# Extra products on TensorE, into an unread bank, ahead of 21 seven-product units

## The chip, the cores and the metric

One core of one Trainium2 chip runs the whole program. The metric is the device time in microseconds (us) of one execution. The kernel before took 2302.98 us (median of 3 runs, 2296.51 to 2308.91).

## What is computed

A sequence of 512 tokens of width 1024 goes through three residual blocks with a gated feed-forward network (FFN), a recurrent token mixer, two more mixers and two cross-attentions. Four of its stages are the first ("up") matrix products of the FFNs, which is where the change sits:

```python
def swiglu_ffn(x, w_in, w_out):
    gate, up = jnp.split(x @ w_in, 2, axis=-1)
    return (jax.nn.silu(gate) * up) @ w_out

def conv_ffn(x, w_up, conv_w, conv_b, w_down):
    up = x @ w_up
    a, g = up[..., :D_FF_2], up[..., D_FF_2:]
    g = causal_dwconv(g, conv_w) + conv_b
    return (jax.nn.gelu(g) * a) @ w_down
```

`swiglu_ffn` runs twice (up phases 0 and 1), `conv_ffn` twice (up phases 2 and 3). The first product is 512 x 1024 by 1024 x 5632, all in float32.

## The kernel before, in words

**Precision.** Each float32 operand is split into a high and a low part of type float32r (`w_hi`, `w_lo` for weights, `u_hi`, `u_lo` for activations). A product of two operands is three matmuls on TensorE: high by high, low by high, high by low. One call of `mm` with float32r operands is one MATMUL record in the trace (and one LDWEIGHTS record, PEld); one with plain float32 operands is two of each.

**Phases and units.** `PHASES` (L38) lists 20 phases. Each is cut into units of 128 x 2048 weights, which SyncE loads into one of four slots of `raw` (L456, it waits until the unit four back is used up); ScalarE makes `w_hi` from it (L1283) and VectorE makes `w_lo` (L1841). An up phase has 22 units (u = 0 to 21). A unit yields 256 columns of the result for the 512 tokens.

**Seven-product units.** From u = 3 of each up phase on (`FIRST`, L27) a unit is not done as eight block products, but as seven, in the manner of Strassen and Winograd, with sums of weight blocks (`s23`, `s4`) and of activation blocks (`t_hi`, `t_lo`) that VectorE, GpSimd and ScalarE prepare. One block product is `product` (L622): 4 steps of 128 rows by three matmuls, so 12 matmuls of 128 x 256 at L628. A unit issues 7 of them, 84 matmuls. `seven_unit` (L646) writes to three banks of PSUM, b, b + 1 and b + 2, where b is 0 for even and 4 for odd u (`up_bank`, L361); banks 3 and 7 stay empty in these units. ScalarE and VectorE copy the partial results out and release TensorE through the semaphores `copied` and `results`.

**Order.** TensorE's program is written out by hand. In `seven_unit` it waits for the split weights (`w_split`, L654) and for the banks (`bank_wait`, L655); then come the first product (A11 B11), the second, the fourth product of the unit before (`fourth_product`, L638), and the others, each behind its waits. After unit 21 the down phase begins: matmuls of 128 x 512 at L757, and the last fourth product among them (L776).

**Other lines that are named.** L611: the feature tiles, units of eight products (128 x 256 and 128 x 512). L722: token tiles of 128 x 256. L745: transposes of 128 x 128. L919 and L926: plain float32 products of 128 x 128 and 128 x 512. L846: `warm`, plain float32 products of `ones` by `ones` at the kernel's start, 19 calls.

Of the kernel before, what the change touches and what calls it, by code (L numbers as in the profile page):

```python
# [4 lines left out]
P = 128  # L5
T = 512
# [20 lines left out]
FIRST = {0: 3, 1: 3, 2: 3, "c": 4, 3: 3}  # L27
SEVEN1 = KF
ORDER = (0, 1, 2, "c", 3)
NAME = {0: "up0", 1: "up1", 2: "up2", "c": "cin", 3: "up3"}  # L30
UP_GEN = {0: "start", 1: "mixout", 2: "wo0", "c": "down2", 3: "wo1"}
TH = {f: n for n, f in enumerate(ORDER)}
SEVENS = {f: range(FIRST[f], 12 if f == "c" else SEVEN1) for f in ORDER}
NTH_SEVEN = {fu: n for n, fu in enumerate((f, u) for f in ORDER for u in SEVENS[f])}

# [37 lines left out]
def build(nc, a):  # L73
# [5 lines left out]
    with ctx:  # L79
# [5 lines left out]
        def at(name, shape, dt, off):  # L85
            return nc.alloc_sbuf_tensor_at(name, shape, dt, offset=BASE + int(off))
# [8 lines left out]
        u_hi = at("u_hi", [P, KD, T], f32r, X0 + 16 * KB + 192)  # L95
# [4 lines left out]
        w_hi = at("w_hi", [P, SLOTS, FULL], f32r, X0 + 80 * KB + 512)  # L100
        C0 = X0 + 112 * KB + 512
        ident = at("ident", [P, P], f32, C0)
        ones = at("ones", [P, P], f32, C0 + 512)
# [122 lines left out]
        bank = ctx.enter_context(nc.psum_tensor("bank", [P, 8, T], f32))  # L226
# [79 lines left out]
        def gemm_at(name, u, m=1):  # L306
            return 2 * (IN0[name] + u) + m + 1
# [11 lines left out]
        def freed(name, u):  # L319

            kind, n = name.rstrip("0123"), int(name[-1]) if name[-1].isdigit() else 0
            if kind == "up":
                return ffn_banks, KF * n + u + 1
            if kind == "mixin":
                if u < 6:
                    return SIG["hgrn_input"], u + 1
                if u < 8:
                    return SIG["mconv_done"], 2 * u - 10
                if u < 10:
                    return SIG["mlstm_v"], u - 7  # L330
                if u == 10:
                    return SIG["mlstm_gate"], 1
                return (SIG["hgate_in"], u - 10) if u < 13 else (SIG["mgate_raw"], 1)
            if kind == "ab":
                return (SIG["pool_in"], SIG["sgu_v"], SIG["sgu_u"])[u // 2], u % 2 + 1
            if kind == "kv":
                return SIG["mem_low"], 8 * n + u + 1
            return (SIG["c_product"], u + 1) if u < 8 else (SIG["c_y"], u - 7)
# [12 lines left out]
        def is_seven(f, u):  # L351
            return u in SEVENS[f]

        def unit_of(g):

            for f in ORDER:
                if is_seven(f, g - U0[NAME[f]]):
                    return NTH_SEVEN[f, g - U0[NAME[f]]]
            return None

        def up_bank(f, u):  # L361

            if u < FIRST[f]:
                return 4 if u == 3 else 2 * (u % 2)
            return 4 * (u % 2)

        def hidden_at(f, u):

            return freed(NAME[f], u)

# [8 lines left out]
        def first_of_run(f, u):  # L379
            return not is_seven(f, u - 1)  # L380
# [8 lines left out]
        def copied_at(f, u, which):  # L389

            return copied, 3 * NTH_SEVEN[f, u] + ["A11 B11", "S1 T1", "U"].index(which) + 1
# [18 lines left out]
        def block_b(t, k, n):  # L410

            return t[:, 4 * k:4 * k + 4, n * 256:n * 256 + 256]
# [122 lines left out]
        def _(gp):  # L535
# [5 lines left out]
            def rest_weight_sums(f, u):  # L541

                j, w = NTH_SEVEN[f, u], raw[:, (U0[NAME[f]] + u) % SLOTS, :]
                s2, s4 = s23_raw[:, j % 2, 0:QS], s4_raw[:, j % 2, :]
                gp.wait_ge(first_sum, j + 1)
                at = list(SEVENS[f]).index(u)
                if at >= 2:
                    gp.wait_ge(gemm_done, gemm_at(NAME[f], SEVENS[f][at - 2], 0))
                G.tensor_tensor(s2, w[:, 2 * QS:3 * QS], w[:, 0:QS], ALU.subtract).then_inc(second_sum, 1)  # L549
# [42 lines left out]
        def _(pe):  # L592
            mm = nc.tensor.matmul
            def parts_of(name):

                hi, lo = (u_hi, u_lo) if name in NAME.values() else (s_hi, s_lo) if name in ("mixin", "ab") else (a_hi, a_lo)
                return (w_hi, hi), (w_lo, hi), (w_hi, lo)

            def bank_wait(name, u):

                if u >= 2:
                    pe.wait_ge(*freed(name, u - 2))
# [19 lines left out]
            def product(b, weights, c0, moving, first):  # L622


                (w, low), (m_high, m_low) = weights, moving
                for k in range(KD // 2):
                    for i, (st, mv) in enumerate(((w, m_high), (low, m_high), (w, m_low))):
                        done = mm(bank[:, b, 0:256], st[:, c0 + k * P:c0 + k * P + P], mv[:, k, :],  # L628
                                  start=(first and k == 0 and i == 0), stop=(k == KD // 2 - 1 and i == 2), skip_group_check=True)
                return done  # L630

            def b_block(k, n):
                return block_b(u_hi, k, n), block_b(u_lo, k, n)

            def t_block(n):
                return t_hi[:, n - 1, :, :], t_lo[:, n - 1, :, :]

            def fourth_product(f, u):  # L638

                s, b = (U0[NAME[f]] + u) % SLOTS, up_bank(f, u)  # L640
                if u == FIRST[f]:
                    pe.wait_ge(t_split, 4 * TH[f] + 4)
                pe.wait_ge(*c22_at(f, u))
                product(b, (w_hi[:, s, :], w_lo[:, s, :]), 3 * QS, t_block(4), False).then_inc(gemm_done, 1)

            def seven_unit(f, u):  # L646
                name = NAME[f]
                j, s, b = NTH_SEVEN[f, u], (U0[name] + u) % SLOTS, up_bank(f, u)
                w = w_hi[:, s, :], w_lo[:, s, :]
                s23 = s23_hi[:, j % 2, :], s23_lo[:, j % 2, :]  # L650
                s4 = s4_hi[:, j % 2, :], s4_lo[:, j % 2, :]
                run_starts = first_of_run(f, u)

                pe.wait_ge(w_split, U0[name] + u + 1)  # L654
                bank_wait(name, u)  # L655
                if u == FIRST[f]:
                    pe.wait_ge(t2_sum, TH[f] + 1)
                product(b, w, 0, b_block(0, 0), True).then_inc(product_done, 1)
                if u == FIRST[f]:
                    pe.wait_ge(t_split, 4 * TH[f] + 1)  # L660
                product(b + 1, w, 2 * QS, t_block(1), True).then_inc(product_done, 1)
                if run_starts:
                    product(b + 2, w, QS, b_block(1, 0), True).then_inc(product_done, 1)
                else:
                    fourth_product(f, u - 1)
                pe.wait_ge(s_split, j + 1)
                if u == FIRST[f]:
                    pe.wait_ge(t_split, 4 * TH[f] + 2)
                pe.wait_ge(*copied_at(f, u, "A11 B11"))
                product(b, s23, 0, t_block(2), False).then_inc(product_done, 1)  # L670
                pe.wait_ge(*copied_at(f, u, "S1 T1"))
                product(b + 1, s4, 0, b_block(1, 1), False).then_inc(product_done, 1)
                if not run_starts:
                    product(b + 2, w, QS, b_block(1, 0), True).then_inc(product_done, 1)
                if u == FIRST[f]:
                    pe.wait_ge(t_split, 4 * TH[f] + 3)
                pe.wait_ge(*copied_at(f, u, "U"))
                product(b, s23, QS, t_block(3), False).then_inc(gemm_done, 1)

            def up_units(f):  # L680

                name = NAME[f]
                for u in range(2, UNITS[name]):
                    if is_seven(f, u):
                        seven_unit(f, u)
                        continue
                    pe.wait_ge(w_split, U0[name] + u + 1)
                    bank_wait(name, u)
                    if u == 3:
                        pe.wait_ge(t2_sum, TH[f] + 1)  # L690
                    for m in range(2):
                        feature_tile(name, u, m, slice(0, T), up_bank(f, u)).then_inc(gemm_done, 1)
# [2002 lines left out]
```

## Time and profile before

| what | value |
|---|---|
| runs of the kernel | 2296.51, 2302.98 and 2308.91 us (median 2302.98) |
| profiled execution, first to last instruction (span) | 2300.6 us |
| PE busy | 2282.9 us (99%), 15278 matmuls |
| VectorE, ScalarE, GpSimd busy | 1544.7, 1021.5, 353.4 us |
| DMA | 238.83 MB, mean 104 GB/s |

The page gives the profiled execution by its span alone, which lies 2.4 us under the median of the three runs. PE stands for TensorE's matmuls. A matmul's own record lasts longer than its place in the stream, because matmuls are pipelined; the pace of a stream is read from the start of one matmul to the start of the next, or from the length of a piece of the chain divided by its count.

### The profile page before, as it was taken

To read this page: it belongs to the slowest core of one execution; us is meant where nothing else is said; L and a number is where in the kernel's file an instruction comes from. 1 tells how busy PE (TensorE), PEld (TensorE's weight loads), DVE (VectorE), ACT (ScalarE), POOL (GpSimd) and SP (SyncE) were. 2 spreads that over 40 slices of the span, in tenths; PEclk is the share of its full clock that TensorE was granted. 3 is DMA by queue.
4 is the path that set the end of the run, shared out by engine and by line. 5 is a ranking of instruction groups with operands and counts; after the bars stand their busy time and mean duration, and the time that the engine had idled before them with its cause. 6 is when DMAs were issued, how large, how long until landed. Compare 5 with 4: busy or idle time off the path is not lost.

```text
span 2300.6 us, 35526 instructions
## 1 busy us (share of the span) xinstructions
PE 2282.9 (99%) x15278; PEld 2089.5 (91%) x15278; DVE 1544.7 (67%) x1752; ACT 1021.5 (44%) x1283; POOL 353.4 (15%) x222
## 2 busy tenths in 40 slices
PE   9999999999999999999999999999999999999998
PEld 8999889898799998898988999988998988999987
DVE  7777436574587773356746999835886656999835
ACT  5554335455555552333442455532453433555521
POOL 2332000230123320001000322100230000322100
PEclk9999999999999999999999999999999999999999
DMA  4323323212133333142521233232323522222331
GB/s 171 106 99 109 128 73 138 74 37 92 37 110 111 111 111 119 60 184 73 183 75 63 101 111 107 99 125 74 110 93 128 201 74 74 92 102 102 129 109 56
DMA packets 34732, 238.83 MB, mean 104 GB/s; under 512 B 4108, under 2 KB 4492, under 8 KB 6800
## 3 DMA queue, kind: packets, MB, share of 16 engines
q1 hardware_dynamic: 34432, 236.56, 29.0%
q8 instruction: 120, 1.97, 0.3%
q14 instruction: 36, 0.29, 0.0%
q10 hardware_dynamic: 144, 0.00, 0.0%
HBM read 234.46 MB, written 2.10 MB: 103 GB/s over the span
## 4 chain that ended last, share of the span: by engine, by line
PE 93%; DVE 5%; issue 1%; ACT 1%; DMA 1%; POOL 0%; DVEq 0%; SPq 0%
PE bank L628 33%; PE bank L757 29%; PE bank L611 15%; PE bank L722 4%; PE bank L1109 4%; PE bank L745 1%; PE bank L963 1%; PE bank L1137 1%; PE bank L1158 1%; DVE s_lo L1957 1%; DMA raw<-w_full 1%; DVE t_lo L1970 1%; DVE w_lo L1841 0%; PE bank L895 0%; PE bank L905 0%
## 5 line engine op out<-in xcount | busy, mean ns | idle before, releaser
L1841 DVE TENSOR_TENSOR w_lo<-raw,w_hi 128x2048 fp32r<-128x2048 f32 x207 | 477.4, 2307 | 366.5 <-ACT w_hi L1283 310.4
L1283 ACT ACTIVATE w_hi<-raw 128x2048 fp32r<-128x2048 f32 x207 | 395.0, 1908 | 328.3 <-DMA raw<-w_full 321.0
L757 PE MATMUL bank<-w_hi,h_hi 128*128 128x512 f32 x692 | 269.8, 390 | 0.0
L757 PE MATMUL bank<-w_hi,h_lo 128*128 128x512 f32 x692 | 269.3, 389 | 0.0
L757 PE MATMUL bank<-w_lo,h_hi 128*128 128x512 f32 x692 | 269.3, 389 | 0.0
L549 POOL TENSOR_TENSOR s_raw<-raw 128x512 f32<-128x512 f32 x84 | 118.5, 1410 | 550.4 <-PE bank L628 422.1
L628 PE MATMUL bank<-t_hi,w_hi 128*128 128x256 f32 x672 | 188.4, 280 | 3.2 <-DVE ch_late L1993 2.4
L628 PE MATMUL bank<-u_hi,w_hi 128*128 128x256 f32 x672 | 188.4, 280 | 3.1 <-DVE h L2040 2.9
L628 PE MATMUL bank<-t_hi,s_hi 128*128 128x256 f32 x672 | 188.3, 280 | 0.1
L628 PE MATMUL bank<-t_hi,w_lo 128*128 128x256 f32 x672 | 187.9, 280 | 0.0
L628 PE MATMUL bank<-t_lo,w_hi 128*128 128x256 f32 x672 | 187.9, 280 | 0.0
L628 PE MATMUL bank<-u_hi,w_lo 128*128 128x256 f32 x672 | 187.9, 280 | 0.0
L628 PE MATMUL bank<-u_lo,w_hi 128*128 128x256 f32 x672 | 187.9, 280 | 0.0
L628 PE MATMUL bank<-t_hi,s_lo 128*128 128x256 f32 x672 | 187.8, 280 | 0.0
L628 PE MATMUL bank<-t_lo,s_hi 128*128 128x256 f32 x672 | 187.8, 280 | 0.0
L757 PEld LDWEIGHTS bank<-w_lo,h_hi 128*128 128x128 f32 x692 | 129.9, 188 | 26.7
L757 PEld LDWEIGHTS bank<-w_hi,h_hi 128*128 128x128 f32 x692 | 129.9, 188 | 26.7
L757 PEld LDWEIGHTS bank<-w_hi,h_lo 128*128 128x128 f32 x692 | 129.9, 188 | 26.6
L551 POOL TENSOR_TENSOR s_raw<-raw,s_raw 128x512 f32<-128x512 f32 x84 | 131.8, 1569 | 6.6
L628 PEld LDWEIGHTS bank<-t_hi,w_hi 128*128 128x128 f32 x672 | 127.9, 190 | 4.4 <-DVE ch_late L1993 2.7
L628 PEld LDWEIGHTS bank<-u_hi,w_hi 128*128 128x128 f32 x672 | 127.9, 190 | 4.2 <-DVE w_lo L1841 2.9
L611 PE MATMUL bank<-u_hi,w_hi 128*128 128x256 f32 (+1 forms) x416 | 128.4, 309 | 0.8 <-DVE u_lo L1916 0.5
(385 smaller groups left out, 6093.5 us busy)
## 6 DMA issues: line engine op xcount, KB each, us to landing
raw<-w_full SPq DMA_DIRECT2D x207, 1024.0 KB, 4.9
rows_ab<-rows SPq DMA_DIRECT2D x8, 1024.0 KB, 6.9
x<-x SPq DMA_DIRECT2D x4, 512.0 KB, 4.7
mem_raw<-mem SPq DMA_DIRECT2D x2, 1024.0 KB, 8.5
out<-x SPq DMA_DIRECT2D x3, 512.0 KB, 2.6
raw<-w_full SPq DMA_DIRECT2D x2, 512.0 KB, 7.2
ab_rows<-ab_rows SPq DMA_DIRECT2D x1, 768.0 KB, 6.5
wg_raw<-w_gates SPq DMA_DIRECT2D x1, 512.0 KB, 7.3
```

What stands on the lines that cost most here:

```text
L549: G.tensor_tensor(s2, w[:, 2 * QS:3 * QS], w[:, 0:QS], ALU.subtract).then_inc(second_sum, 1)
L551: G.tensor_tensor(s4, w[:, QS:2 * QS], s2, ALU.subtract).then_inc(rest_sums, 1)
L611: last = mm(bank[:, b + m, cols], w[:, s, c0:c0 + P], act_in[:, k, cols], start=(k == 0 and j == 0), stop=(k == KD - 1 and j == 2))
L628: done = mm(bank[:, b, 0:256], st[:, c0 + k * P:c0 + k * P + P], mv[:, k, :], start=(first and k == 0 and i == 0), stop=(k == KD // 2 - 1 ...
L722: last = mm(bank[:, b, c0:c0 + 256], act_in[:, k, tok(t)], w[:, s, k * 256:k * 256 + 256], start=(k == 0 and j == 0), stop=(k == KD - 1 an ...
L745: last = nc.tensor.transpose(pair(b)[:, k, :], src[:, row, k * P:(k + 1) * P], ident[:, :])
L757: done = mm(bank[:, 2 * t + n, :], act_in[:, k, tok(t)], w[:, s, c0:c0 + T], start=(first and r == 0 and j == 0), stop=(last and r == 1 an ...
L963: last = mm(level_bank(l)[:, h * NT + n, :], both, later, start=True, stop=True)
L1109: last = mm(bank[:, b + m, 0:MEM], *ops, start=(k == 0 and j == 0), stop=(k == KD - 1 and j == 2))
L1137: last = mm(bank[:, b + t // 2, (t % 2) * MEM:(t % 2) * MEM + MEM], q[:, 2 * (h % 2) + d, tok(t)], k[:, 2 * h + d, :], start=(d == 0 and i ...
L1283: S.activation(w_hi[:, u % SLOTS, :], raw[:, u % SLOTS, :], ACT.Copy).then_inc(w_hi_done, 1)
L1841: V.tensor_tensor(w_lo[:, u % SLOTS, :], raw[:, u % SLOTS, :], w_hi[:, u % SLOTS, :], ALU.subtract).then_inc(w_split, 1)
```

## The change

A table names, for 21 pairs of up phase and unit, a kind of extra product and a count or a width. In `seven_unit` the extra products stand behind the waits and ahead of the first product of the unit. They write to bank b + 3, which nothing reads, and they raise no semaphore.

```diff
@@ -27,6 +27,10 @@
+BETWEEN = {(0, 7): ("wide", 1), (0, 9): ("wide", 2), (0, 11): ("wide", 3), (0, 13): ("wide", 4), (0, 16): ("const", 1),
+           (1, 7): ("const", 1), (1, 10): (240, 1), (1, 13): (248, 1), (1, 16): ("wide", 1), (1, 18): ("weights", 1),
+           (2, 7): ("const", 1), (2, 9): (240, 1), (2, 11): (248, 1), (2, 13): (192, 1), (2, 15): (128, 1), (2, 17): ("weights", 2),
+           (3, 7): ("plain", 1), (3, 10): ("plain", 4), (3, 12): ("wide", 1), (3, 14): ("weights", 1), (3, 17): ("weights", 4)}
@@ -643,6 +647,21 @@
+            def between(f, u, s, b):
+
+                kind, n = BETWEEN.get((f, u), ("", 0))
+                for _ in range(n if isinstance(kind, str) else 1):
+                    if kind == "const":
+                        mm(bank[:, b, 0:P], ones[:, :], ones[:, :], start=True, stop=True, skip_group_check=True)
+                    elif kind == "wide":
+                        mm(bank[:, b, :], w_hi[:, s, 0:P], u_hi[:, 0, :], start=True, stop=True, skip_group_check=True)
+                    elif kind == "plain":
+                        mm(bank[:, b, :], w_hi[:, s, 0:P], w_hi[:, s, 0:T], start=True, stop=True, skip_group_check=True)
+                    elif kind == "weights":
+                        mm(bank[:, b, :], u_hi[:, 0, 0:P], w_hi[:, s, 0:T], start=True, stop=True, skip_group_check=True)
+                if isinstance(kind, int):
+                    mm(bank[:, b, 0:kind], w_hi[:, s, 0:P], u_hi[:, 0, 0:kind], start=True, stop=True, skip_group_check=True)
+
             def seven_unit(f, u):
@@ -655,6 +674,7 @@
                 bank_wait(name, u)
                 if u == FIRST[f]:
                     pe.wait_ge(t2_sum, TH[f] + 1)
+                between(f, u, s, b + 3)
                 product(b, w, 0, b_block(0, 0), True).then_inc(product_done, 1)
```

Here P is 128 and T is 512, so "wide", "plain" and "weights" are 512 columns wide, "const" is 128 columns of plain float32, and a number is the width itself. In the table stand 25 products of 512 columns ("wide" 12, "weights" 8, "plain" 5), 3 of "const", and 6 narrow ones (240 and 248 twice each, 192, 128).

## Rows read from the trace of the kernel before

**Rows 1.** The page: span, busy time, and TensorE's granted clock in 40 slices.

```profile
span 2300.6 us, 35526 instructions
...
PE 2282.9 (99%) x15278; PEld 2089.5 (91%) x15278; DVE 1544.7 (67%) x1752; ACT 1021.5 (44%) x1283; POOL 353.4 (15%) x222
...
PEclk9999999999999999999999999999999999999999
```

**Rows 2.** Waits of PE, longest first (us in total, times, longest).

```profile
PE bank L628 <- DVE h L2040: 2.9, 4, 1.0
PE bank L628 <- DVE ch_late L1993: 2.4, 1, 2.4
```

**Rows 3.** The chain in order of time (start us, length us, what): longest pieces.

```profile
81.70 154.29 PE bank L628 x1308
...
710.51 148.50 PE bank L628 x1308
...
1334.91 154.29 PE bank L628 x1308
...
2017.91 154.29 PE bank L628 x1308
```

**Rows 4.** Stretches of those pieces: us, busy (count), PEclk, DMA share, GB/s.

```profile
82.00:235.90 153.90, 153.90 (x1309) 153.90 (x1308) 109.34 (x154) 77.51 (x109) 43.36 (x28) 1.00 0.32 110
710.90:858.90 148.00, 148.00 (x1308) 148.00 (x1307) 109.07 (x154) 77.23 (x109) 43.38 (x28) 1.00 0.33 115
1335.20:1489.10 153.90, 153.90 (x1309) 153.90 (x1308) 138.75 (x184) 86.37 (x125) 36.34 (x28) 1.00 0.31 110
```

**Rows 5.** Line 628 in up phase 0, from 82 us (durations min/median/max ns).

```profile
L628 PE MATMUL bank<-t_hi,s_hi x128: 281/281/359, 81.7 to 235.5; 128*128 128x256 f32 x128
```

**Rows 6.** The same in up phase 1, from 711 us.

```profile
L628 PE MATMUL bank<-t_hi,s_hi x127: 276/276/285, 710.9 to 858.5; 128*128 128x256 f32 x127
```

**Rows 7.** The chain: 512 columns, plain float32 of 128 and 512, transposes.

```profile
240.17 103.37 PE bank L757 x456
...
394.84 3.57 PE bank L919 x32
...
409.72 3.43 PE bank L926 x8
...
1252.34 1.75 PE bank L745 x16
```

**Rows 8.** Line 846 (`ones` by `ones`, 19 calls).

```profile
L846 PE MATMUL bank<-ones x38: 275/275/579, 1.1 to 12.8; 128*128 128x128 f32 x38
```

**Rows 9.** SyncE's waits (us in total, times, longest).

```profile
SPq L456 <- PE bank L628: 818.1, 84, 12.8
```

**Rows 10.** The chain: shorter pieces of line 628 early in the up phases.

```profile
48.61 17.70 PE bank L628 x156
70.50 11.17 PE bank L628 x96
...
677.94 8.18 PE bank L628 x72
...
699.33 11.16 PE bank L628 x96
...
1326.16 8.75 PE bank L628 x72
...
2009.16 8.75 PE bank L628 x72
```

**Rows 11.** The chain: 256 columns right behind 512 columns or plain float32.

```profile
238.75 1.41 PE bank L628 x12
...
398.41 11.31 PE bank L722 x96
...
861.75 1.41 PE bank L628 x12
...
1491.97 1.41 PE bank L628 x12
...
2174.97 1.41 PE bank L628 x12
```

## The prediction, made before the changed kernel ran

> **What bounds the kernel now.** First the page: TensorE is busy 99% of 2300.6 us, VectorE 67%, and the granted clock stands at its upper level in all 40 slices [rows 1]. Then the waits of PE: the longest entries are 2.9 us and 2.4 us in total [rows 2]. So whatever lengthens TensorE's stream lengthens the kernel, and idle time that could swallow it is a few microseconds, none of it in the stretches that the change touches: each up phase ends in one unbroken piece of 1308 matmuls of 128 x 256 [rows 3], with PE busy throughout [rows 4].
>
> The third view is the one that decides. Those four pieces hold the same 1308 matmuls, yet three take 154.29 us and that of up phase 1 takes 148.50 us [rows 3]: 117.96 ns against 113.53 ns from one matmul to the next, 4.43 ns apart. Granted clock and DMA traffic do not explain it: the clock is 1.00 in both and the DMA rate is no lower where the matmuls are faster (115 against 110 GB/s) [rows 4]. Nor do a few stalls: the matmuls of one group have a median of 281 ns in the slow piece with a minimum of 281, and 276 with a minimum of 276 in the fast one [rows 5, 6]. So line 628 has two paces, and a stream that has taken one keeps it for 150 us. Pieces that follow a pause or a change of width take either. The short ones early in phases 0 and 1 are fast: 17.70 us over 156 and 8.18 over 72 make 113.5 and 113.6 ns, and the 96s (11.17 and 11.16 us), which hold a pause of some 0.4 us, fit the fast pace too; those of phases 2 and 3 (8.75 us over 72, 121.5 ns with a pause inside) are slow [rows 10]. Behind 512 columns or plain float32, 256 columns ran slow each time shown: 1.41 us over 12 is 117.5 ns, 11.31 over 96 is 117.8 [rows 11].
>
> **What the change adds.** It removes and moves nothing; no DMA, wait or semaphore is added. It adds TensorE work at 21 places behind satisfied waits, so its own time lies wholly on the path.
>
> - 25 products of 512 columns. Matmuls of that width go at 103.37 us / 456 = 227 ns [rows 7]; I take 0.23 us, since a lone one between 256s breaks a settled stream. 25 x 0.23 = 5.75 us.
> - 3 plain float32 products of 128 columns. 19 calls left 38 records [rows 8], so each is two records; such records go at 3.57 / 32 = 0.112 us [rows 7]. 3 x 2 x 0.112 = 0.67 us.
> - 6 narrow float32r products (1296 columns in all). No row shows this type under 256 columns. Lower bound: one pass each at the pace of 128-column transposes, 1.75 / 16 = 0.109 us [rows 7], 0.65 us in all. Upper bound: treated as plain float32, where four products of 512 columns (two records each) took 3.43 us [rows 7], 1.67 ns per column, 2.17 us in all. I take 0.65, as the nearest rows are the single-record float32r products of 256 columns.
>
> Sum: 7.1 us, up to 8.6. What is late by it: ScalarE's and VectorE's copies follow the products, and the reloads wait for TensorE anyway (SyncE waited 818.1 us for line 628) [rows 9]. Their work beside the stream (109 and 78 us in 154; 139 and 86 in phase 2) [rows 4] leaves cover, so nothing else grows.
>
> **The second term is the pace.** Each place is a change of width, type or source inside the stream, and such changes are where the trace shows the pace chosen anew. From the first place (u = 7) to the end of a phase lie 15 units of 84 matmuls; at 4.43 ns that is 0.372 us per unit, 5.58 us per phase, 22.3 us for four. Bounds: no gain or loss at all if the pace is kept; -16.7 us if phases 0, 2 and 3 all turn fast (3 x 5.58) and phase 1 stays; +5.6 us if phase 1 turns slow and the others stay. What I take: the pace is drawn anew at each place, and about a third of the units come out fast. In the up phases 5 of the 10 pieces in [rows 3, 10] were fast; behind another width or type none of the five in [rows 11]. A third lies between, nearer to the slow end, since every place is such a change of width or type. Then phase 1 loses 5.58 and all phases together gain 22.3 / 3 = 7.4.
>
> Sum: +7.1 + 5.6 - 7.4 = +5.3 us. Against the profiled execution that is 2300.6 + 5.3 = 2305.9; that span lies 2.4 us below the median of the runs, so for the measured time 2302.98 + 5.3, which is **2308 us**, +0.2%. The runs, 2296.51, 2302.98 and 2308.91, stand 6.5 and 5.9 us apart, about one phase's 5.79 (154.29 - 148.50) [rows 3]; I read that as an estimate that the number of fast phases differs from run to run, so the median may move by one such step.
>
> **The rivals.**
>
> *Only the cost counts (25%).* The pace is left as it was at the start of each phase, or the difference of paces has a cause that the products do not touch. For it: a pace held over 1308 matmuls through all the waits of 15 units [rows 3]. Against it: pieces before and behind a disturbance differ (phase 0 fast over 156 and 96, then slow over 1308) [rows 3, 10]. Time: 2302.98 + 7.1 = 2310, to 2311.6 with the dear narrow products. [...]
>
> *Every place ends slow (20%), slower than before.* The products act like the 512 columns and plain float32 of [rows 11]: whatever the pace before, 256 columns behind them run slow. Then phase 1 loses its pace at its first place (u = 7, a plain float32 product) and nothing is won: 2302.98 + 7.1 + 5.6 = 2315.7, to 2317.2, or +0.55 to +0.62%. It decides once fewer than about one unit in twenty is fast (the bound of +0.5%, 2314.5, leaves 1.2 us, which is 3 units of 60).
>
> *Most places end fast (13%).* With three quarters of the units fast the gain is 16.7: 2302.98 + 7.1 + 5.6 - 16.7 = 2299; with all of them, 2293.4. For it: the fast pieces in [rows 10] after short pauses; against it [rows 11].
>
> The forecast itself has 42%. That the products are dropped can hardly be: the program is written instruction by instruction.
>
> **How the numbers follow.** About 0.5% is what a measurement of this kernel can tell from no change: below 2291.5 or above 2314.5. Slower: two thirds of the rival "every place ends slow" (0.14) and a little of the others, 0.16. Faster would need nearly all units fast and a run with a faster start: 0.04. Same: 0.80. The range takes in most of the rivals on both sides: from 2297 (four fifths of the units fast, 2302.98 + 12.7 - 17.9 = 2297.8) to 2317 (all slow with dear narrow products).
>
> **What would show it.** In the changed trace: 37 more matmul records than 15278 if the narrow products are one record each, 43 if two. Between the first matmul of an extra product and the next of the unit, about 0.23 us per wide product, 0.22 per "const" and 0.11 to 0.42 per narrow one. The stretches between two places show line 628 at a median of 276 or 281 ns, and the pace changes at the places rather than elsewhere; "only the cost counts" is right if phase 1 stays at 276 and the others at 281 from end to end; "every place ends slow" if all stretches behind u = 7 are at 281. The prediction is wrong if a third pace appears, if PE gets idle time at the places (some 0.2 us at each would add 4 us), or if the time moves in a phase that the change does not touch.

## The result and the profile after

The changed kernel took 2307.8 us (median of 20 runs, 2302.95 to 2310.14). The kernel before, in 20 runs beside it, took 2299.65 us (2289.45 to 2310.05). The ratio is 1.0033, with a 95% interval of 1.002 to 1.0046. Two things are to be seen already: the change costs a third of a per cent, and the runs of the changed kernel spread over 7 us where those of the kernel before spread over 21.

The page of the changed kernel (the run of 2305.23 us) has 37 more matmuls than [rows 1], 15315, so each narrow product is one record and each "const" two:

```profile
span 2303.4 us, 35600 instructions
...
PE 2284.5 (99%) x15315; PEld 2090.0 (91%) x15315; DVE 1542.3 (67%) x1752; ACT 1022.1 (44%) x1283; POOL 352.3 (15%) x222
```

The waits of PE are still small (the longest entry is 3.2 us in total), none at the places. The chain in order of time (start, length, what) now shows each long piece of [rows 3] cut at the places. `product` has moved to line 632. These are the pieces of line 632 from the last 48 matmuls of unit 6 to the end of each up phase; the extra products stand in the gaps between them:

```profile
81.19 5.71 PE bank L632 x48
87.11 19.79 PE bank L632 x168
107.36 19.79 PE bank L632 x168
127.84 19.05 PE bank L632 x168
147.82 28.57 PE bank L632 x252
176.60 57.14 PE bank L632 x504
...
708.12 5.89 PE bank L632 x48
714.24 29.68 PE bank L632 x252
744.03 28.59 PE bank L632 x252
772.73 29.68 PE bank L632 x252
802.65 19.79 PE bank L632 x168
822.67 39.57 PE bank L632 x336
...
1338.21 5.70 PE bank L632 x48
1344.13 19.06 PE bank L632 x168
1363.30 19.79 PE bank L632 x168
1383.21 19.79 PE bank L632 x168
1403.08 19.81 PE bank L632 x168
1422.95 19.84 PE bank L632 x168
1443.25 47.62 PE bank L632 x420
...
2020.84 5.89 PE bank L632 x48
2026.95 29.68 PE bank L632 x252
2057.54 19.79 PE bank L632 x168
2077.56 19.05 PE bank L632 x168
2096.84 29.68 PE bank L632 x252
2127.45 47.60 PE bank L632 x420
```

(The four groups are phases 0 to 3.) Two readings come out of these lines.

First, the pace. 168 matmuls take 19.79 to 19.84 us (117.8 to 118.1 ns each) or 19.05 to 19.06 us (113.4 ns), and nothing between: the two paces of [rows 3], and the pace changes at the places. In phase 0 one "wide" leaves the stream slow, two leave it slow, three turn it fast (127.84), four leave it fast, and so does "const". In phase 1 the product of 240 columns turns it fast (744.03) and that of 248 slow again (772.73). In phase 2 the same 240 turns a fast stream slow (1363.30).

Second, the products' own time is the gap between the end of one piece and the start of the next. Ahead of 127.84 it is 127.84 - 107.36 - 19.79 = 0.69 us for three "wide"; ahead of 744.03 it is 744.03 - 714.24 - 29.68 = 0.11 for 240 columns; ahead of 176.60, 0.21 for "const". The six narrow ones have gaps of 0.06 (128 columns) to 0.12 us, 0.59 us together. All 21 gaps add up to 2.50, 0.92, 1.05 and 2.52 us by phase, 6.99 us in all.

The four pieces of [rows 3] together took 611.37 us. From their first matmul to their last, places included, the same matmuls now take 613.54 us: 6.99 us of own time, less 4.8 us for the pace. In the changed trace 28 of the 60 units behind the first places are fast, against the 15 of phase 1 before; 13 units at 0.372 us are the 4.8. The rest of the 2.8 us between the two spans (0.6 us) lies outside them.

### The profile page after: what moved, and what is told of

Read it like the earlier page. It is cut to its first block, busy times and chain, and to the rows that moved or that the text cites. A ratio compares the mean times of both kernels' runs of the same rounds, so it can differ in the third digit from the quotient of the medians.

```text
span 2303.4 us, 35600 instructions
## 1 busy us (share of the span) xinstructions
PE 2284.5 (99%) x15315; PEld 2090.0 (91%) x15315; DVE 1542.3 (67%) x1752; ACT 1022.1 (44%) x1283; POOL 352.3 (15%) x222
## 4 chain that ended last, share of the span: by engine, by line
PE 90%; DVE 6%; issue 2%; POOL 1%; ACT 1%; DMA 0%; DVEq 0%; SPq 0%; ACTq 0%; POOLq 0%
PE bank L632 30%; PE bank L777 29%; PE bank L615 15%; PE bank L1129 4%; PE bank L742 4%; PE bank L765 1%; PE bank L983 1%; PE bank L1157 1%; PE bank L1178 1%; DVE w_lo L1861 1%; DVE s_lo L1977 1%; DVE t_lo L1990 1%; DVE s_lo L1978 1%; POOL s_raw L555 0%; ACT w_hi L1303 0%
```

## The experiments

All of them keep the code of `between` and put another table in the place of its own (the third also lets a place hold several kinds). None changes what is computed; the extra results go unread. Where the table is one line, `product` stands at line 629. Each is compared with the kernel before, run on the same chip. An all-slow kernel without extra products is put at 2308.2 us in what follows: the profiled span of before, 2300.6, plus 1.8 us that a run takes beyond its span (2305.23 - 2303.4 after), plus 5.8 us for its one fast phase.

### Two "weights" ahead of unit 7

```diff
+BETWEEN = {(f, 7): ("weights", 2) for f in range(4)}
```

> Two products of the kind "weights" ahead of unit 7 of each up phase, and no other extra product. Own cost 8 x 0.23 = 1.8 us. Theory A (two paces, and the kind of the extra product decides which one follows): in the trace after, the slow stream of phase 2 turned fast behind this kind, so all four phases run at 113.5 ns from unit 7 to their end, a fast median of 276 ns in all four; against the kernel before, where on average something like one or two of four phases are fast, that is some 10 us less, about 2290 us, and the runs spread little. Theory B (two paces, drawn by lot at any disturbance): one to three of the four phases fast, about 2301 us, with a spread as wide as before. Theory C (only the products' own time counts): paces as without them, before + 1.8 us.

Measured: 2292.99 us (2286.79 to 2304.76), ratio 0.9979 [0.9959, 0.9998]. The extra work made the kernel a little faster. The profiled run was one of 2304.76 us; in its chain one phase is fast and three are slow:

```profile
88.27 148.40 PE bank L629 x1260
...
718.57 142.82 PE bank L629 x1260
```

1260 matmuls, all that follow the place, take 148.40 or 142.82 us: 5.58 us per phase, as the prediction had it. A as stated falls (this kind left three slow streams slow), and so does C (before + 1.8 us). B isn't excluded by this run, though its time, 2301, was missed. The runs lie some 5.6 us apart in groups, with four of the ten near 2287 to 2289.5, where 2308.2 + 1.8 - 22.3 = 2287.7 stands for four fast phases.

### Four "plain" ahead of unit 7

```diff
+BETWEEN = {(f, 7): ("plain", 4) for f in range(4)}
```

> Four products of the kind "plain" ahead of unit 7 of each up phase, and no other extra product. Own cost 16 x 0.23 = 3.7 us. Theory A (the kind decides): in the trace after, the stream of phase 3 stayed slow behind this kind, so all four phases run at 117.9 ns (median 281 ns) from unit 7 on; the time is that of an all-slow kernel and the cost, about 2308 + 3.7 = 2312 us, with little spread. Theory B (by lot): one to three phases fast, 2299.7 + 3.7 = about 2303 us. Theory C (own time only): before + 3.7 us and the spread of before.

Measured: 2311.89 us, all four runs between 2311.34 and 2312.55; ratio 1.006 [1.0037, 1.0083]. All four pieces of 1260 are slow, also that of phase 0, whose stream had come fast (48 matmuls in 5.70 us) from the last pause:

```profile
82.03 5.70 PE bank L629 x48
88.65 148.40 PE bank L629 x1260
```

This is what A expected, and B and C are out: 16 products with 3.7 us of their own cost some 14 us, since every run lost the phases that a run of before has fast. It also confirms the level of the all-slow kernel: 2311.89 - 3.7 = 2308.2.

### All extra products at the end of each phase

```diff
+BETWEEN = {(0, 21): (("wide", 10), ("const", 1)), (1, 21): (("const", 1), (240, 1), (248, 1), ("wide", 1), ("weights", 1)),
+           (2, 21): (("const", 1), (240, 1), (248, 1), (192, 1), (128, 1), ("weights", 2)),
+           (3, 21): (("plain", 5), ("wide", 1), ("weights", 5))}
```

> All the extra products of the change, of the same kinds and in the same phases, but all ahead of unit 21, the last of each phase, so that at most 84 matmuls of a phase follow them. This leaves their own time and takes their power over the pace away. Theories A and B: the paces up to unit 21 are those of the kernel before, so the time is before + 7.1 us with the wide spread of the kernel before (some 20 us from the fastest to the slowest run), and the trace shows each phase in one pace from its last pause to unit 21. Theory C: the same time as the changed kernel and its narrow spread (7 us). A price per place rather than per product would show as less than 7 us, since there are 4 places in place of 21.

Measured: 2304.78 us, 2294.17 to 2310.99, ratio 1.0022 [1.0003, 1.0042], so 1 to 10 us more than before, and 17 us from the fastest run to the slowest. The same work without its hold on the pace gives a like time and the wide spread back. `product` is at line 631 here:

```profile
81.89 138.98 PE bank L631 x1224
...
708.00 144.40 PE bank L631 x1224
```

Phase 0 stayed fast and phase 1 slow up to unit 21, as their last pause left them. The four gaps ahead of unit 21 come to 7.17 us: there is no price per place.

### The changed kernel once more

No edit.

> The changed kernel once more, unaltered, for a second trace of the same 21 places. Theory A (the kind of product, and the pace it meets, decide what follows): at each place where the pace met is the same as in the first trace, the pace behind it is the same too. Theory B (by lot): about 9 of the 21 places differ. Under both the records of the extra products are the same, the narrow ones one record each.

Measured: 2308.18 us, one run. In phase 2 the stream met the first places in the other pace than in the trace above:

```profile
1346.04 19.79 PE bank L632 x168
1365.94 19.06 PE bank L632 x168
1385.11 19.79 PE bank L632 x168
```

Here "const" met a slow stream and kept it slow; 240 columns turned it fast, 248 slow. At the 18 places that met the same pace in both traces, the pace behind them was the same in all 18; only the first three of phase 2 differ. So it is no lot at each place. The total of fast units was 28 in both traces, and the four pieces were as long to 0.3 us; the 3.0 us between the two spans (2303.4 and 2306.4) lie in other stages, in small pieces, and their cause is open.

### Four "plain", then one "wide"

```diff
+BETWEEN = {(f, u): kind for f in range(4) for u, kind in ((7, ("plain", 4)), (9, ("wide", 1)))}
```

> In every up phase four "plain" products ahead of unit 7 (which left the stream slow from either pace in all phases so far) and one "wide" ahead of unit 9 (which, 168 matmuls behind four "plain", turned the stream fast in both traces of the changed kernel, in phase 3). An all-slow kernel without extra products is near 2308 us (the profiled run of before, 2300.6 + 1.8 around the span, and 5.8 for its fast phase). Theory A (product and met pace decide, in any phase): fast from unit 9 in all four phases, 13 units x 0.372 x 4 = 19.3 us less, 20 products x 0.23 = 4.6 us more: about 2293.5 us, with a spread of 1 to 2 us as behind four "plain" alone. Theory A2 (the place in the phase, its slot or bank, decides too): some phases stay slow, in every run the same ones: a narrow spread at 2293.5 + 4.84 per slow phase, at most 2312.8. Theory B (by lot): a spread as wide as before around 2303 us.

Measured: 2298.89 us (2293.09 to 2305.99), ratio 1.0012 [0.9989, 1.0035], no difference. All phases were slow behind the "plain" products, and three of four fast behind the "wide" (123.77 us over 1092); phase 0 stayed slow (128.62). The spread is too wide for A and for A2: what four "plain" leave is always slow, and yet not always the same.

### One product of 248 columns, then one of 240

```diff
+BETWEEN = {(f, u): kind for f in range(4) for u, kind in ((7, (248, 1)), (9, (240, 1)))}
```

> In every up phase one product of 248 columns ahead of unit 7 (which left the stream slow from either pace in both traces of the changed kernel) and one of 240 columns ahead of unit 9 (which turned the pace over whenever it was met: slow to fast three times, fast to slow once). Theory A: fast from unit 9 in all four phases: 2308 + 8 x 0.11 - 19.3 = about 2290 us, with a narrow spread. Theory A2 (place decides too): a narrow spread, 4.84 us more per phase that stays slow, at most 2309. Theory B (by lot): near 2299 us and as wide as before.

Measured: 2293.95 us (2288.5 to 2300.49), ratio 0.9986 [0.9963, 1.001], unclear. Phases 0 to 2 did as expected. In phase 3 the 248 columns met a slow stream and turned it fast, and 240 turned that slow:

```profile
2017.91 19.06 PE bank L629 x168
2037.07 128.62 PE bank L629 x1092
```

### One product of 240 columns

```diff
+BETWEEN = {(f, 7): (240, 1) for f in range(4)}
```

> One product of 240 columns ahead of unit 7 of each up phase, no other; own cost 4 x 0.11 = 0.4 us. Theory A (this kind turns the pace over, whichever it meets): phases that come fast from the last pause turn slow and the others fast, so the spread stays as wide as before, and the median goes to about 2308 + 0.4 - 2.2 x 5.6 = 2296 us if on average 1.8 of four phases come fast before. In the trace each phase has the other pace behind unit 7 than ahead of it. Theory B (by lot): some phases keep their pace. Theory C (own time only): all keep it, before + 0.4 us.

Measured: 2303.54 us (2293.99 to 2309.64), ratio 1.0025 [1.0003, 1.0048]. Phases 0 and 2 went from slow to fast, phase 3 from fast to slow; phase 1, slow, stayed slow. One exception is enough to refute "turns whatever it meets", and all phases keeping their pace (C) is refuted by the other three. One product of 0.11 us moved its phase by 5.58 us either way.

### One, two and three "wide"

```diff
+BETWEEN = {(f, u): ("wide", n) for f in range(4) for u, n in ((7, 1), (9, 2), (11, 3))}
```

> The first three places of phase 0 (one "wide" ahead of unit 7, two ahead of unit 9, three ahead of unit 11) in all four phases and no others. In both traces of the changed kernel phase 0 left them slow, slow and fast. Theory A: the same in all phases: 2308 + 24 x 0.23 - 11 units x 0.372 x 4 = 2308 + 5.5 - 16.4 = about 2297 us with a narrow spread. Theory A2 (place, slot or bank decide too): phase 0 as before, others not, the same in every run: up to 2309.4. Theory B (by lot): wide spread around 2304 us.

Measured: 2300.34 us (2297.97 to 2303.7), ratio 1.0008 [0.9985, 1.003]. Phases 0 to 2 went slow, slow, fast, as phase 0 had in the changed kernel. In phase 3 one "wide" met a slow stream and turned it fast, two left it fast, three turned it slow:

```profile
2043.75 19.05 PE bank L629 x168
2063.48 108.83 PE bank L629 x924
```

By now the answers sort themselves. Over all traces, those of the four runs that follow included, a **fast** stream has answered each kind in one way only: "weights" 2, "wide" 4, "wide" 2 and "const" leave it fast; "plain" 4, "wide" 1, "wide" 3, "weights" 1, 240 and 248 make it slow. A **slow** stream has answered "wide" 1, 3 and 4, "weights" 2, 240 and 248 in both ways. The next runs test this (A3).

### Four "wide", twice

```diff
+BETWEEN = {(f, u): ("wide", 4) for f in range(4) for u in (7, 9)}
```

> Four "wide" products ahead of units 7 and 9 of each up phase, 32 in all, own cost 32 x 0.23 = 7.4 us on an all-slow 2308 us. This kind was met only by a fast stream so far (phase 0 of the changed kernel, twice) and left it fast. Theory A3 (what a kind does to a fast stream is fixed; what it does to a slow one depends on which of several alignments the slow stream has): no phase goes from fast to slow at a place; slow ones get two tries, so more than half of the phases are fast in the end: 2294 to 2303 us, and in the trace no place goes from 276 to 281 ns. Theory B (each place a lot at about 45%): near 2305 us, with falls from fast to slow at the places.

Measured: 2305.42 us (2294.24 to 2306.45), ratio 1.0019 [1.0001, 1.0038]. No place went from fast to slow, as A3 has it, but its time was missed. Two phases came slow and stayed slow through both tries, and one turned at the first:

```profile
109.07 128.62 PE bank L629 x1092
...
2031.17 19.05 PE bank L629 x168
2051.15 123.77 PE bank L629 x1092
```

A second try is not a fresh draw here.

### Two "weights", three times

```diff
+BETWEEN = {(f, u): ("weights", 2) for f in range(4) for u in (7, 9, 11)}
```

> Two "weights" products ahead of units 7, 9 and 11 of each up phase, 24 in all, own cost 24 x 0.23 = 5.5 us. This kind left a fast stream fast (once), and a slow one fast (twice, phase 2 of the changed kernel) or slow (three times). Theory A3: no falls from fast to slow, three tries for a slow stream: 85% of the units or more fast, 2308 + 5.5 - 0.85 x 22.3 = about 2295 us, below the kernel before. Theory B (a lot at each place): near 2303 us, with falls at the places.

Measured: 2293.04 us, all ten runs from 2291.35 to 2294.12, ratio 0.998 [0.9962, 0.9999]. All four phases were fast behind every place; phases 0 and 3 had come slow, as here phase 0:

```profile
81.35 5.89 PE bank L629 x48
87.71 19.06 PE bank L629 x168
```

2308.2 + 5.5 - 22.3 = 2291.4 was the floor with all units fast; theory B's falls did not occur.

### Four "plain", then three "wide"

```diff
+BETWEEN = {(f, u): kind for f in range(4) for u, kind in ((7, ("plain", 4)), (9, ("wide", 3)))}
```

> Four "plain" products ahead of unit 7 (slow behind them in every case so far, from either pace) and three "wide" ahead of unit 9 (slow to fast in five cases of five, fast to slow in one). Own cost 28 x 0.23 = 6.4 us. Theory A3, if the alignment that four "plain" leave is one that three "wide" turn: all phases fast from unit 9, 2308 + 6.4 - 19.3 = about 2295 us with a narrow spread; if it is not in some phases, 4.84 us more for each. Theory B (a lot): near 2304 us with a wide spread.

Measured: 2295.74 us (2293.08 to 2301.68), ratio 0.9981 [0.9965, 0.9997]. Three phases turned fast at unit 9 and phase 3 did not; seven runs lie near 2295 and three some 5 us above, one phase's 4.84.

### Two "weights", twice

```diff
+BETWEEN = {(f, u): ("weights", 2) for f in range(4) for u in (7, 9)}
```

> Two "weights" products ahead of units 7 and 9 of each up phase, the place ahead of unit 11 left out: 16 products, own cost 16 x 0.23 = 3.7 us. Once ahead of unit 7 (the first experiment) gave a median of 2293 us with runs from 2287 to 2305, three times gave 2293 us with runs from 2291 to 2294. Theory A3 (fast stays fast behind this kind, each further try turns more of the slow alignments): with two tries enough, all phases fast, 2308 + 3.7 - 22.3 = 2289.5 us, 1.8 us under the three tries, and a spread of some 3 us; if a slow alignment is left that needs the third try, single runs 4 to 5 us higher. If a try does nothing and the narrow spread of the three had another cause, the spread of the first experiment (18 us).

Measured: 2290.06 us (2286.93 to 2291.47) against 2297.98 us of the kernel before in the same runs, ratio 0.9956 [0.9939, 0.9973]. The expected 2289.5 us, with two tries enough, was met, and this version is faster than the kernel before, as the changed kernel (1.0033) is not. All four phases are fast (the pieces of phases 1 and 2 are as long as these two):

```profile
107.45 123.78 PE bank L629 x1092
...
2036.87 123.78 PE bank L629 x1092
```

In this trace the first place had already turned both phases that came slow, and the second merely kept them. What a second place does otherwise can be read from the weight loads of the traces. A step of `product` is three matmuls, each with its own weight load: high weights by high activations, low weights by high, high weights by low (in the lines below in this order). In a fast stream all three loads have a median of 188 ns. In a slow stream one of the three has 192, in step after step, and which one it is differs from stream to stream. In the run with four "plain" and one "wide", the stream between the two places had the first load long in phase 0, which "wide" left slow, and the third in phase 1, which "wide" turned fast (durations min/median/max ns):

```profile
L629 PEld LDWEIGHTS bank<-u_hi,w_hi x12: 192/192/193, 95.3 to 106.2; 128*128 128x128 f32 x12
L629 PEld LDWEIGHTS bank<-u_hi,w_lo x12: 187/188/188, 95.4 to 106.3; 128*128 128x128 f32 x12
L629 PEld LDWEIGHTS bank<-u_lo,w_hi x12: 187/188/188, 95.5 to 106.4; 128*128 128x128 f32 x12
...
L629 PEld LDWEIGHTS bank<-u_hi,w_hi x12: 187/188/188, 726.3 to 737.2; 128*128 128x128 f32 x12
L629 PEld LDWEIGHTS bank<-u_hi,w_lo x12: 187/188/188, 726.4 to 737.3; 128*128 128x128 f32 x12
L629 PEld LDWEIGHTS bank<-u_lo,w_hi x12: 192/192/193, 726.5 to 737.5; 128*128 128x128 f32 x12
```

In the first experiment phase 0 came with the third load long, and two "weights" left it slow with the second one long:

```profile
L629 PEld LDWEIGHTS bank<-t_hi,w_hi x120: 187/188/188, 89.4 to 230.4; 128*128 128x128 f32 x120
L629 PEld LDWEIGHTS bank<-t_hi,w_lo x120: 192/192/193, 89.5 to 230.5; 128*128 128x128 f32 x120
L629 PEld LDWEIGHTS bank<-t_lo,w_hi x120: 187/188/188, 89.6 to 230.6; 128*128 128x128 f32 x120
```

Once this alignment (first, second or third load long) is counted in, a slow stream too has answered each kind in one way only. That holds at all 118 places of the twelve traces with one kind at a place: 36 pairs of a kind and a stream met, 28 of them met more than once. Of the 36 places in the last four traces, 26 had a pair that the earlier traces hold, and all 26 gave the same answer. The kinds that had seemed to answer in two ways, and four "plain" (what follows, and at how many places):

| kind | met fast | met slow, first long | met slow, second long | met slow, third long |
|---|---|---|---|---|
| one "wide" | second (4) | second (4) | not met | fast (6) |
| three "wide" | second (1) | second (1) | fast (5) | fast (3) |
| four "wide" | fast (5) | not met | second (4) | fast (1) |
| two "weights" | fast (17) | fast (1) | fast (5) | second (3) |
| four "plain" | third (5) | first (3) | third (3) | third (3) |
| 240 columns | first (3) | fast (6) | fast (2) | second (1) |
| 248 columns | first (5) | first (2) | not met | fast (1) |

So one place with two "weights" leaves a stream of the third alignment slow, in the second, and by the table a second place turns that fast; a third place has nothing left to do. No trace shows both steps in one phase, but the runs fit: with two places all ten lie within 4.5 us of each other, with one they spread over 18. Four "wide" keep a stream of the second alignment as it is, however often they come. The table was read from the traces after the last run; no run was made to test it.

## Why the prediction was right, and what in it was not

**Bound.** Right: the waits of PE stayed at a few microseconds and the extra products' time stood in TensorE's stream in full. No idle time appeared at the places, and the late placement, four places in place of 21, had the same own time.

**Own time.** Forecast 7.1 us (to 8.6), measured 6.99 in the trace. The lower bound for the narrow products held: one record each, 0.59 us of gaps for the six against 0.65.

**Two paces.** Right in kind and in size: 148.40 against 142.82 us over 1260 matmuls is the 5.58 us of the prediction.

**How many units come out fast.** The step that failed was "the pace is drawn anew at each place, and about a third of the units come out fast": the share was 28 of 60 in both traces, so the gain term was 10.4 us in place of 7.4, and the word "drawn" was wrong. The second trace repeated 18 of 18, a fast stream answered each kind in one way throughout, and so did a slow one of known alignment: what follows a place is decided by the kind and the stream it meets, not drawn. [rows 11], all slow, were no guide: three "wide" turned a slow stream fast in eight cases of nine, and plain float32 ("const") left a fast one fast.

**The basis.** The sum started from a profiled run with one long phase fast and from a median of three runs. The median of 20 runs was 3.3 us lower, 8.5 us below the all-slow 2308.2, which makes 1.5 phases fast, an estimate. So the kernel before was faster than taken, and the changed kernel gained more by the pace than taken; the two errors have opposite signs in the difference. They don't explain all of it. All-slow, own time and 28 fast units make 2308.2 + 7.0 - 10.4 = 2304.8 us; the two traced runs, both with 28, took 2305.23 and 2308.18, and the median lies 3.0 us above the sum. How many units were fast in the other runs isn't known, and these 3 us stay unexplained. That 2308 was hit to 0.2 us is luck: the larger gain and the 3 us cancel. Forecast was +5.3 us, measured +0.33% [0.2, 0.46], 4.6 to 10.6 us.

**The rivals.** "Only the cost counts" gave 2310 and fits the time almost as well; the time alone can't refute it. The trace does: the pace changes at the places, and single products of 0.11 us moved phases by 5.58 us. Nor is there one spacing per width: 256 columns ran at 117.8 and at 113.3 ns, in pieces of 1260, in one run. The Trainium skill (TensorE: Matmul & The Clock Gate, section "Back-to-back issue gap") gives a stream of weight loads and matmuls one measured spacing each for 128 and for 512 columns, about 81 and 131 ns. The trace does not agree for 512 columns, which ran at 227 ns [rows 7]. The changed kernel's traces have 28 fast units of 60, and the kernel before has some 1.5 phases of four (the estimate above): a similar share, by accident of the table. That is why the result looks like own time alone. "Every place ends slow" is what four "plain" do: 2311.89 us. "Most places end fast" is what two "weights" do when repeated.

**The spread.** The estimate that the number of fast phases differs from run to run is borne out: where the trace fixes all phases (all slow, or all fast) the runs lie within 1 to 5 us, and where it leaves them as they come, within 16 to 23.

## What to carry to other kernels

When the same instruction shape has two medians in one trace (here 276 and 281 ns) at one granted clock, compare whole stretches: the stream may hold one of two paces, and the last disturbance chose it. Read the weight loads as well: here they told slow streams apart that the matmuls' medians did not. Such a kernel's run-to-run spread is a sum of such choices, so a few runs, or one profile, are a poor basis for a difference of half a per cent. An extra product whose answer is known can fix the choice, and here 16 unread products that cost 3.7 us made the kernel 0.4% faster.

## What the runs showed that was not expected

- There are two paces, but four kinds of stream. Both paces last for more than a thousand matmuls. Behind a fast stream each kind had one outcome in every trace, while slow streams that look alike by their matmuls' medians answered 240 columns or two "weights" in both ways. They differ in which of a step's three weight loads lasts 192 ns in place of 188, and with that known their answers are fixed too. What sets the two paces, and why a kind of product moves a stream from one alignment to another, was not found.
- Small differences matter: in phase 0 of the run with 248 and then 240 columns, the first left a slow stream slow, and the second, 8 columns narrower and 168 matmuls later, turned it fast. Both met a stream with the first load long.
